# mLSTM steps beside the projection of a hybrid encoder: one step behind each half of a chunk, scores one step ahead

**Trace summary.** How to read it: one execution, slowest core, us unless ns; L and a number is a source line. 1 busy time by engine, 2 the same in 40 slices (tenths; PEclk the granted TensorE clock), 3 DMA queues, 4 the chain that set the end, 5 groups by cost and what they waited for, 6 DMA issues and landing times. The chain is left out here.

```text
span 4008.1 us, 56900 instructions
## 1 busy us (share of the span) xinstructions
PE 3752.4 (94%) x20128; PEld 3383.7 (84%) x20128; DVE 2233.6 (56%) x4277; ACT 2032.0 (51%) x4141; POOL 1241.7 (31%) x966
## 2 busy tenths in 40 slices
PE   8999999998889999969989999999988899999698
PEld 8999999997787777747789999999978777787477
DVE  5233345523448888857652333455244488888576
ACT  5233334611128888766552333346212388887664
POOL 0000011012217777745400000110122177777454
PEclk9999999998899999989989999999988999999899
DMA  4455364345641111035443443443555411110364
GB/s 153 134 147 147 119 184 151 94 127 154 166 109 36 32 32 34 25 91 185 155 151 125 131 140 119 161 149 94 138 159 152 111 33 32 32 40 20 104 194 139
DMA packets 560475, 450.75 MB, mean 112 GB/s; under 512 B 179040, under 2 KB 518464, under 8 KB 557120
## 3 DMA queue, kind: packets, MB, share of 16 engines
q1 hardware_dynamic: 559904, 446.07, 37.3%
q10 hardware_dynamic: 288, 1.05, 0.1%
HBM read 301.25 MB, written 136.32 MB: 109 GB/s over the span
## 5 line engine op out<-in xcount | busy, mean ns | idle before, releaser
L778 PE MATMUL pj_acc<-h_hi,pj_whi 128*128 128x384 f32 x2976 | 1059.3, 356 | 2.9 <-DVE h_lo L1208 2.9
L778 PE MATMUL pj_acc<-h_lo,pj_whi 128*128 128x384 f32 x2976 | 1014.4, 341 | 0.0
L778 PE MATMUL pj_acc<-h_hi,pj_wlo 128*128 128x384 f32 x2976 | 1013.5, 341 | 0.0
L1800 POOL TENSOR_TENSOR ga_plo<-ga_prob,ga_phi 128x512 fp32r<-128x512 f32 (+1 forms) x594 | 766.1, 1301 | 428.9 <-ACT ga_prob L1742 408.9
L1822 DVE TENSOR_REDUCE pl_mx<-ga_ps_x 128x1 f32<-128x512 f32 (+1 forms) x760 | 511.6, 680 | 142.8 <-PE ga_ps_x L1683 130.4
L778 PEld LDWEIGHTS pj_acc<-h_hi,pj_whi 128*128 128x128 f32 x2976 | 577.3, 194 | 13.0 <-DVE h_lo L1208 3.7
L778 PEld LDWEIGHTS pj_acc<-h_lo,pj_whi 128*128 128x128 f32 x2976 | 575.7, 193 | 9.7
L778 PEld LDWEIGHTS pj_acc<-h_hi,pj_wlo 128*128 128x128 f32 x2976 | 572.5, 192 | 0.0
L1740 ACT ACTIVATE ga_phi<-ga_ps_s 128x512 fp32r<-128x512 f32 (+1 forms) x792 | 469.3, 593 | 188.6 <-PE ga_ps_s L1700 182.2
L1742 ACT ACTIVATE ga_prob<-ga_ps_s 128x512 f32<-128x512 f32 (+1 forms) x792 | 465.4, 588 | 16.4 <-DVE ga_plo L1800 14.0
L1492 POOL TENSOR_TENSOR rq_sw<-rq_sw,rq_trig 128x384 f32<-128x384 f32 x48 | 52.5, 1093 | 1242.1 <-DMA rq_sw<-pj_ring 1242.1
(11 more groups left out here) (231 smaller groups left out, 6648.4 us busy)
## 6 DMA issues: line engine op xcount, KB each, us to landing
pj_w<-in_w_in SPq DMA_DIRECT2D x62, 512.0 KB, 3.7
dl_kv<-dil_kv SPq DMA_DIRECT2D x108, 256.0 KB, 2.9
ml_qk<-mqk SPq DMA_DIRECT2D x72, 384.0 KB, 3.7
proj<-pj_ring SPq DMA_DIRECT2D x132, 192.0 KB, 2.9
fi_z<-proj SPq DMA_DIRECT2D x36, 640.0 KB
rq_trig<-in_trig SPq DMA_DIRECT2D x48, 384.0 KB, 4.1
gqk<-rq_parts SPq DMA_DIRECT2D x48, 384.0 KB, 3.6
ml_kv<-tokmaj SPq DMA_DIRECT2D x72, 256.0 KB, 4.2
```

The source lines that it names most:

```text
L778: mm = pe.matmul(acc[s % 2][:, 0:CHUNK], wt[u][:, t, :], ht[:, t, tok], start=(t == 0 and i == 0), stop=(t == KT - 1 and i == 2))
L1800: vector.tensor_tensor(p_lo[r][:, 0:w], prob[f % 2][:, 0:w], p_hi[r][:, 0:w].bitcast(F32), ALU.subtract).then_inc(sem, 1)
```

**Old kernel.**

- median of 3 runs: 4018.07 us (4016.64 to 4019.0)
- the profiled execution, its own time: 4009.89 us
- its span, first to last instruction: 4008.1 us
- mean granted clock of PE: 0.965 of 2.4 GHz
- busy: PE, DVE, ACT, POOL: 94%, 56%, 51%, 31%
- PE, the chunk's three kinds of matmul (line 778): 1059.3 + 1014.4 + 1013.5 us, 8928 of them
- PE, the mLSTM's scores (line 854): 105.2 us, 288

**Reference program.**

```python
def step(carry, xs):
    C, n, m = carry
    qc, kc, vc, ic, fc = xs
    ...
    w_intra = jnp.exp(d_intra - m_row[..., None]) * jnp.einsum('bhld,bhsd->bhls', qc, kc)
    w_inter = jnp.exp(d_inter - m_row)
    num = (w_inter[..., None] * jnp.einsum('bhld,bhde->bhle', qc, C)
           + jnp.einsum('bhls,bhse->bhle', w_intra, vc))
    ...
    h = num / jnp.maximum(jnp.abs(den), jnp.exp(-m_row))[..., None]
    ...
    C_new = decay[..., None, None] * C + jnp.einsum('bhsd,bhse->bhde', kw, vc)
```

**Modification.**

`ml_beside(s)` gives the same two steps a slot, now as plain numbers. On PE the chunk is cut in two halves of four row tiles (12 matmuls) each; behind each half comes one step, first its successor's scores and then its own products: half chunk, scores(m+1), products(m), half chunk, scores(m+2), products(m+1). The accumulation of the chunk stays open across the first step; the other products write other PSUM banks. `done` is raised in the second half. On DVE, weigh_scores(m+1) and outputs(m) stand in the first half, then, in odd slots, the eviction, weigh_scores(m+2) and outputs(m+1); this group now stands ahead of the other helpers of the slot. ACT's exponentials stay two steps ahead and where they were. On SP store and load alternate: store(m-1), load(m+3), store(m), load(m+4), so that a step is stored one step earlier than before relative to the loads. POOL's list is as it was, and there are still three sets of buffers.

```diff
--- before.py
+++ after.py
@@ -494,7 +494,7 @@
         def ml_beside(s):
 
             n = s - ML_AT
-            return [(m, m + 2) for m in (2 * n, 2 * n + 1) if -2 <= m < NSTEP]
+            return [m for m in (2 * n, 2 * n + 1) if -2 <= m < NSTEP]
 
         def gate(which, d, c):
             t = gate_cols[:, d * 4 + which, :].rearrange("p (h c) -> p h c", c=NT)
@@ -721,15 +721,16 @@
                     store_chunk(s - 1)
                 if s - GATES_AT in GATE_STEPS:
                     GATE_STEPS[s - GATES_AT]()
-                for m, _ in ml_beside(s - 1):
-                    if m >= 0:
-                        store_step(m)
                 if s == ML_AT - 3:
                     for m in range(NML):
                         load_step(m)
-                for m, _ in ml_beside(s):
-                    if NML <= m + NML < NSTEP and m >= 0:
+                for m in ml_beside(s):
+                    if 0 <= m - 1:
+                        store_step(m - 1)
+                    if 0 <= m < NSTEP - NML:
                         load_step(m + NML)
+                if s == ML_AT + NT:
+                    store_step(NSTEP - 1)
                 if s == LEAD_AT:
                     load_lead()
                 if s == LEAD_AT + 2:
@@ -764,7 +765,7 @@
 
         @block.tensor
         def _(pe):
-            def chunk(s):
+            def chunk(s, rows_=range(KT)):
                 pos, c = place(s)
                 u, tok = pos % 2, slice(c * CHUNK, (c + 1) * CHUNK)
                 if s < NPRE:
@@ -773,11 +774,12 @@
                     past(pe, wlo, WEIGHTS, pos + 1)
                 if s >= 2:
                     past_evicted(pe, s - 2)
-                for t in range(KT):
+                for t in rows_:
                     for i, (wt, ht) in enumerate(((w_hi, h_hi), (w_hi, h_lo), (w_lo, h_hi))):
                         mm = pe.matmul(acc[s % 2][:, 0:CHUNK], wt[u][:, t, :], ht[:, t, tok],
                                        start=(t == 0 and i == 0), stop=(t == KT - 1 and i == 2))
-                mm.then_inc(done, 1)
+                if KT - 1 in rows_:
+                    mm.then_inc(done, 1)
 
             def turn_rows(t):
                 past(pe, h_ok, NT, t + 1)
@@ -905,7 +907,13 @@
                     turn_rows(t)
                 chunk(2 * c + 1)
             for s in range(NPRE, NSLOT):
-                chunk(s)
+                for half in range(2):
+                    chunk(s, range(half * KT // 2, (half + 1) * KT // 2))
+                    for m in ml_beside(s)[half:half + 1]:
+                        if 0 <= m + 1 < NSTEP:
+                            ml_scores(m + 1)
+                        if m >= 0:
+                            ml_products(m)
                 scored, turning, weighed = blocks(s)
                 if scored is not None:
                     score(scored)
@@ -916,11 +924,6 @@
                     weigh(weighed)
                 if s == GATES_AT + 14:
                     turn_gates()
-                for m, ahead in ml_beside(s):
-                    if m >= 0:
-                        ml_products(m)
-                    if ahead < NSTEP:
-                        ml_scores(ahead)
                 for m in maxes_beside(s):
                     max_product(m)
                 if s == MAX_AT + NMAX0 // MAXES:
@@ -1161,9 +1164,9 @@
                     GATE_STEPS[s - GATES_AT]()
                 if s == GATES_AT + 14:
                     copy_gates()
-                for _, ahead in ml_beside(s):
-                    if ahead < NSTEP:
-                        ml_weights(ahead)
+                for m in ml_beside(s):
+                    if m + 2 < NSTEP:
+                        ml_weights(m + 2)
                 if s == LEAD_AT:
                     fill_keys()
                 if s == MAX_AT + NMAX0 // MAXES:
@@ -1448,8 +1451,14 @@
                         split(new)
                 if s == NPRE + 1:
                     scale_gains()
-                if s % 2 == 1:
-                    evict(dve, copy, s, ev_dve)
+                for half in range(2):
+                    if half and s % 2 == 1:
+                        evict(dve, copy, s, ev_dve)
+                    for m in ml_beside(s)[half:half + 1]:
+                        if 0 <= m + 1 < NSTEP:
+                            weigh_scores(m + 1)
+                        if m >= 0:
+                            ml_outputs(m)
                 scored, turning, weighed = blocks(s)
                 if scored is not None:
                     bias_scores(scored)
@@ -1461,11 +1470,6 @@
                     GATE_STEPS[s - GATES_AT]()
                 if s == ML_AT - 3:
                     ml_start()
-                for m, ahead in ml_beside(s):
-                    if m >= 0:
-                        ml_outputs(m)
-                    if ahead < NSTEP:
-                        weigh_scores(ahead)
                 if s == LEAD_AT:
                     fill_queries()
                 for m in maxes_beside(s):
```

**Outcome.** Faster: a run takes 3.7% less time than it did.

The changed kernel takes **3867.26 us** (median of 4 runs, 3865.24 to 3872.64); the kernel before took 4017.36 us on the same chip. The ratio is 0.9634 (95% interval 0.9614 to 0.9655): 150 us faster. In a later session it was timed once more, 3871.41 against 4015.75, ratio 0.9641 (0.9628 to 0.9655). The profiled execution took 3866.22 us, its span 3864.4, with a mean granted clock of 0.984.

What follows compares the result with a forecast made beforehand. PE was taken as the bound, waiting in mLSTM slots for late loads and losing clock; -150.3 us of idle and clock plus 12 for weight loads gave -138, so 3880 us against the median of 4018.07, range 3855 to 3945.

Steps and rivals of the forecast that it cites:

- What bounds the kernel: mLSTM stage beside the projection: odd steps' loads take 5.3 us, scores want them after 3.1, lacking some 2.2 us a slot.
- The two prices of a wait: PE's 34 mLSTM slots: 83.0 us of idle time plus 67.3 us of lowered clock, 150.3 us together.
- the weight slots: Slots 162 and 168, both layers, load a weight tile: step load goes out late, costing 3 us each, 12 us.
- The slot at full clock: PE's work in one mLSTM slot at full clock takes 10.58 us, read from the first slot of layer 1.
- POOL's order: POOL, mask before the previous step's keys: 9.2 us available, 7.4 needed, 8.0 with the median load; it fits.
- ACT and DVE, hidden: Exponentials, eviction, weighing and outputs beside PE: nothing is late; DVE works 3.1 us of each 5.29 us step.
- SP: Queue of alternating stores and loads: stores never hold up loads, and store(m-1) is issued well before outputs(m+1) want it.
- A: Rival: weight-load slots cost nothing, mLSTM slots take 10.3 to 10.6 us; 3868 down to 3859 us; chance 0.2.
- B: The forecast itself for the whole kernel: 3880 us, 3869 to 3900; chance 0.42.
- C: Rival: in the mLSTM stage idle time goes but clock stays low; 3935 us, spread 3905 to 3960; chance 0.28.
- D: Rival: three buffers too few, wait moves from scores to keys, nothing changes; near 4018 us; chance 0.04.

**Why the prediction was right, point by point.**

*What bounds the kernel*: right. The release of buffers 3.1 us before their wanted use was the cause; taking only that away (scores one ahead) brought 125 us.

*The two prices of a wait*: right in kind, and in sum by some luck. Expected to go were 83.0 us of idle time and 67.3 of clock, 150.3 together; measured are 76.8 of waits and 73.0 of PE's busy time, 149.8. The slot that was the base of the 67.3 was too long, so that the clock's part came out too small, and 6.2 us of waits came back in the weight slots; the two errors cancel. That waits of this length carry the clock with them the kernel with the wait put back shows: 85 us idle, about 50 of clock.

*The slot at full clock*: 10.58 us taken, 10.36 measured, 34 x 0.22 = 7.5 us. The slot that I read it from had a wait of 2.07 us in it, and so the restart behind that wait too. The parts of the slot (10.3) were the better base, and I had kept them as the lower end only.

*The weight slots*: the mechanism was right to the queue (split, weight load, store, step load, scores), the price was mis-sized. Taken were 12 us, 3 a slot with clock; the profile has 6.2 us of waits and four restarts, 7.9 in all over the floor, and no clock. In the second profile of the same kernel, whose waits are 6.5 us, the stage is 366.7 us, 14 over the floor: there 12 would have been about right. The forecast of 3880 is off by 13 us: in the first profile 7.5 for the slot and 4 for these.

*POOL's order*: right. Its keys fit with room to spare and no wait for them appears in the changed kernel; in the kernel with whole chunks there are two, 0.9 us together.

*ACT and DVE, hidden*: right as to PE, but DVE isn't unchanged: see below.

*SP*: right for the order as changed. That every store is in time in the old order too I believed before I ran it, and the runs showed it false in the weight slots.

*The rivals*: the 3867 lies at the edge of A's range (3859 to 3868, chance 0.2), just under B's, but A's reason didn't come out: the weight slots do wait, as B has it, and it is the shorter slot that brings the time down to A. The range held; the likeliest value was 13 us too high. C, the idle time without the clock, didn't come: at a share of 0.82 and 0.83 loads landed no later than before, and where short waits did stay, with halves but scores two ahead, those of up to 1.5 us left the clock at 1.00. Whether a single wait of some 2 us costs clock did turn out to vary from one execution to the next. D fell. The Trainium skill (Perfetto Trace Analysis, "Optimization Strategy") says that equal bubbles can mean too few buffers; in this case three buffers were enough, as the changed kernel with the same three and the kernel with one edited order show; the bubbles meant uneven spacing. A kernel with a fourth buffer wasn't tried.

**What to carry to other kernels.**

When a transfer may start only as a buffer comes free, read from the timeline the distance from each release to its next use, not the average: with two steps side by side one of them can have all the slack. Moving a consumer past another piece of work evens it out, and cost nothing that these runs show. Look for the rare slot in which another load, with a wait of its own, stands ahead in the same queue: there the same spacing fails, and the cure is the order in the queue.

**What the runs showed of the hardware.**

A wait of TensorE of about 2 us had 0 to 5 us of clock behind it, on one and the same kernel, with PE 100% busy at the lower level for as long as 10 us. The stage so differed by 6.6 us between two profiles of the changed kernel. Waits of up to 1.5 us, 30 of them in the kernel with halves but scores two ahead, left the granted clock at 1.00. Beside itself each of the four waits in the changed kernel's first profile cost a restart of about 0.44 us.

DVE was slower beside POOL. The quotient's small operation of 128x4 elements (line 1335 before, 1338 after; duration min/median/max in ns), first in the kernel before, then in the changed one:

```profile
L1335 DVE SCALAR_TENSOR_TENSOR ml_den<-ml_nd x72: 165/166/169, 866.1 to 3125.5; 128x4 f32<-128x4 f32 x72
```

```profile
L1338 DVE SCALAR_TENSOR_TENSOR ml_den<-ml_nd x72: 165/284/1261, 864.1 to 2979.3; 128x4 f32<-128x4 f32 x72
```

In the new order it often falls together with POOL's mask: 60 of the 72 ran while a POOL instruction was busy and took 165 to 1261 ns, the 12 others 165 or 166 ns; before, 71 of 72 found POOL idle. Of the 51 that began during a mask, 37 ended within 0.03 us after its end. DVE's busy time in the stage rose from 108.8 to 120.9 us in layer 0 for the same instructions, and no wait of PE for it appears. That POOL is the cause is argued from the overlap in the timeline, no run took it away; the Trainium skill (GPSIMD Engine Reference, "Specifications") says that POOL shares its SBUF interfaces with VectorE, contended by DVE instructions with two SBUF inputs, as this one has.
